# q and k of layers 1 to 3 made with tokens stationary and turned afterwards in 32 by 32 blocks

**Profiler page.** The page is one execution under the profiler, slowest core; times in us unless marked ns, Lnnn a source line. Parts: engine busy times, 40 slices in busy tenths (PEclk is TensorE's granted clock), DMA queues, the critical chain, the costliest instruction groups (busy, mean ns, idle before and its releaser), DMA issues.

```text
span 2507.2 us, 32901 instructions
## 1 busy us (share of the span) xinstructions
PE 2471.7 (99%) x13110; PEld 2120.8 (85%) x13110; DVE 1695.9 (68%) x2142; ACT 1213.5 (48%) x1637; POOL 41.4 (2%) x51
## 2 busy tenths in 40 slices
PE   8999999999999999999999999999999999999998
PEld 7898888888888887888888888888888878888786
DVE  5887865677877776666566666666665566666655
ACT  5557654544445445444444444444454454444543
POOL 1000000000000000000000000000000000000000
PEclk9999999999999999999999999999999999999999
DMA  7545445687777775887587677767745557677653
GB/s 242 162 136 160 142 138 192 202 263 254 237 223 241 273 249 184 259 264 243 165 258 255 197 247 240 231 211 254 249 135 185 193 172 228 222 226 222 204 194 137
DMA packets 336392, 531.92 MB, mean 212 GB/s; under 512 B 16376, under 2 KB 190784, under 8 KB 336112
## 3 DMA queue, kind: packets, MB, share of 16 engines
q1 hardware_dynamic: 335040, 526.06, 65.7%
q0 software_dynamic: 896, 3.20, 0.4%
q10 hardware_dynamic: 304, 0.57, 0.1%
HBM read 527.67 MB, written 2.10 MB: 211 GB/s over the span
## 4 chain that ended last, share of the span: by engine, by line
PE 63%; issue 30%; DVE 4%; ACT 2%; DMA 0%; POOL 0%; POOLq 0%; SPq 0%; DVEq 0%; ACTq 0%
PE proj L977 20%; PE proj L982 10%; PE proj L996 8%; PE proj L998 8%; PE proj L997 8%; DVE w_lo L1670 2%; PE att L1045 1%; ACT w_hi L1272 1%; PE att L1028 1%; PE att L1091 1%; PE att L1175 1%; DVE slot L1794 1%; PE proj L1003 1%; PE proj L1004 1%; PE proj L1005 0%
## 5 line engine op out<-in xcount | busy, mean ns | idle before, releaser
L1670 DVE TENSOR_TENSOR w_lo<-raw,w_hi 128x1024 fp32r<-128x1024 f32 x804 | 980.9, 1223 | 601.5 <-ACT w_hi L1272 598.7
L1272 ACT ACTIVATE w_hi<-raw 128x1024 fp32r<-128x1024 f32 x804 | 848.1, 1057 | 764.3 <-PE proj L982 410.5
L996 PE MATMUL proj<-w_hi,h 128*128 128x512 f32 (+1 forms) x1800 | 718.7, 399 | 4.6 <-DVE h L1806 3.7
L998 PE MATMUL proj<-w_hi,h 128*128 128x512 f32 (+1 forms) x1800 | 700.4, 389 | 0.0
L997 PE MATMUL proj<-w_lo,h 128*128 128x512 f32 (+1 forms) x1800 | 699.3, 388 | 0.0
L977 PE MATMUL proj<-h,w_hi 128*128 128x512 f32 x2688 | 683.5, 396 | 0.0
L977 PEld LDWEIGHTS proj<-h,w_hi 128*128 128x128 f32 x2688 | 484.1, 189 | 89.0 <-issue 1.4
L996 PEld LDWEIGHTS proj<-w_hi,h 128*128 128x128 f32 x1800 | 339.6, 189 | 72.3 <-issue 8.0
L998 PEld LDWEIGHTS proj<-w_hi,h 128*128 128x128 f32 x1800 | 338.8, 188 | 71.8
L997 PEld LDWEIGHTS proj<-w_lo,h 128*128 128x128 f32 x1800 | 339.7, 189 | 65.2 <-issue 1.0
L982 PEld LDWEIGHTS proj<-h,w_lo 128*128 128x128 f32 x2688 | 366.6, 190 | 26.9
(11 more groups left out here) (232 smaller groups left out, 1460.4 us busy)
## 6 DMA issues: line engine op xcount, KB each, us to landing
raw<-in_a_w_in SPq DMA_DIRECT2D x320, 512.0 KB, 4.6
raw<-in_mod_w SPq DMA_DIRECT2D x192, 512.0 KB, 4.2
raw<-in_w_in_odd SPq DMA_DIRECT2D x128, 512.0 KB, 4.5
raw<-in_b_w_in SPq DMA_DIRECT2D x128, 512.0 KB, 4.0
raw<-in_w_in_even SPq DMA_DIRECT2D x100, 512.0 KB, 3.7
raw<-in_w_out_even SPq DMA_DIRECT2D x32, 512.0 KB, 3.7
raw<-in_w_out_odd SPq DMA_DIRECT2D x32, 512.0 KB, 5.3
raw<-in_a_w_out SPq DMA_DIRECT2D x32, 512.0 KB, 4.1
```

The source lines that it names most:

```text
L996: pe.matmul(o, x_hi[:, xs], hi[:, kk, :], start=start, stop=False)
L998: done = pe.matmul(o, x_lo[:, xs], hi[:, kk, :], start=False, stop=stop)
L1272: act.activation(m.w_hi[u.n % SPLIT_N][:, 0:size], m.raw[i][:, 0:size], ACT.Copy).then_inc(s.hi_ready, 1)
L1670: dve.tensor_tensor(m.w_lo[ring][:, 0:size], m.raw[i][:, 0:size], m.w_hi[ring][:, 0:size].bitcast(F32), ALU.subtract).then_inc(s.lo_dve, 1)
```

**Starting point.**

- time, median of 3 (lowest, highest): 2510.06 us (2508.9, 2510.63)
- span of the profiled execution: 2507.2 us
- TensorE matmul busy: 2471.7 us (99%), 13110 matmuls
- TensorE weight load busy: 2120.8 us (85%), overlaps the matmuls
- VectorE busy: 1695.9 us (68%)
- ScalarE busy: 1213.5 us (48%)
- GpSimd busy: 41.4 us (2%)
- DMA: 531.92 MB, mean 212 GB/s

**Reference program.**

```python
# layer 1: w_in_odd (2048 x 8192): q, k, v, z      layer 3: b_w_in_2 (2048 x 8192): q, k, v, z
# layer 2: a_w_in_2 (2048 x 20480): three groups of q, k, v, then z
parts = jnp.split(h @ w_in, 3 * N_GROUPS + 1, axis=-1)
heads = lambda a: a.reshape(B, S, N_HEADS, HEAD_DIM)          # S = 256, 16 heads of 128
s = jnp.einsum('brnqhd,brnkhd->brnhqk', qb, kw) * (Dh ** -0.5)  # scores contract over the 128 features
p = jnp.exp(s - lse[..., None])
o = jnp.einsum('brnhqk,brnkhd->brnqhd', p, vw)
return o.reshape(B, S, BRANCH_WIDTH) * jax.nn.silu(parts[-1])
```

**Patch.** q and k of layers 1 to 3 become "turn" chunks: made like token chunks (h stationary, 512 weight columns streamed, in units of two k-tiles by 512 columns), 40 chunks of 512 columns in all (8 in layer 1, 24 in layer 2, 8 in layer 3). VectorE then transposes each 32 by 32 block of the 128 by 1024 result into a new tile `stage`, straight from PSUM in layers 2 and 3, in layer 1 from the slot into which ScalarE wrote it with the norm's scale. GpSimd copies the blocks from `stage` to the partition quarter in which they belong, 16 copies of 32 partitions by 256 elements, and waits for its own copies after every four. The scores read q and k from the new layout. One `stage` serves all chunks. For its room the ring of h buffers has 9 places where it had 10. In layers 1 and 3 the order within a group is q, k, v, where it was v, q, k.

```diff
-H_RING = PAIRS + 2
+H_RING = PAIRS + 1
...
+QUAD = 4
+TURN = UNIT // QUAD
...
 # layer 1 (layer 3 alike)
+        q = plan.chunk(1, 2, w, c0, "turn", "slot", slot=a, scaled=True, after_av=free)
+        k = plan.chunk(1, 2, w, D + c0, "turn", "slot", slot=a + 1, after_av=free)
         v = plan.chunk(1, 2, w, 2 * D + c0, "token", "slot", slot=a + 2, after_av=free)
-        q = plan.wide(1, 2, w, c0, slot=a, scale=float(P) ** -0.5, after_av=free)
-        k = plan.wide(1, 2, w, D + c0, slot=a + 1, after_av=free)
-        plan.run(v)
-        plan.run_wide(q)
-        plan.run_wide(k)
-        qkv.append((q[-1], k[-1], v))
+        for c in (q, k, v):
+            plan.run(c)
+        qkv.append((q, k, v))
...
-    done = [stick_items(plan, g, qkv[g][1].last + 2, 5) for g in range(4)]
+    done = [stick_items(plan, g, qkv[g][1].last + 7, 5) for g in range(4)]
...
 # layer 2
-            if k % 3 == 2:
-                c = plan.chunk(2, 4, w, k * D + g * CHUNK, "token", "slot", **place)
-                plan.run(c)
-            else:
-                both = plan.wide(2, 4, w, k * D + g * CHUNK, **place)
-                plan.run_wide(both)
-                c = both[-1]
+            c = plan.chunk(2, 4, w, k * D + g * CHUNK, "token" if k % 3 == 2 else "turn", "slot", **place)
+            plan.run(c)
...
 # PSUM of a turn chunk is free
+            elif b.turn_n and b.layer >= 2:
+                c.psum_sem, c.psum_n = s.stage_full, b.turn_n
...
 # TensorE
-        if c.form == "token":
+        if c.form in ("token", "turn"):
...
 # VectorE
+        elif kind == "evac" and it.chunk.turn_n:
+            c = it.chunk
+            src = m.proj[c.n % 2]
+            if c.layer < 2:
+                src = m.slots[c.slot]
+                w.wait_ge(s.evac_done, c.out_n)
+            w.wait_ge(s.unit_done, c.last + 1)
+            w.wait_ge(s.turned, c.turn_n - 1)
+            blocks = "p (b g j) -> p b g j"
+            dve.transpose(m.stage[:, :].rearrange("p (g b j) -> p b g j", g=QUAD, j=FOLD),
+                          src[:, :].rearrange(blocks, g=QUAD, j=FOLD)).then_inc(s.stage_full, 1)
...
 # GpSimd
+        elif kind == "turn":
+            c = it.chunk
+            w.wait_ge(s.stage_full, c.turn_n)
+            w.wait_ge(s.av_done, c.after_av)
+            w.wait_ge(s.pv_done, c.after_pv)
+            for turn in range(QUAD):
+                for a in range(QUAD):
+                    g = (a + turn) % QUAD
+                    src = m.stage[a * FOLD:(a + 1) * FOLD, g * TURN:(g + 1) * TURN].rearrange("p (b j) -> p b j", j=FOLD)
+                    done = pool.tensor_copy(m.turn_into(c, a)[g * FOLD:(g + 1) * FOLD, :, :], src)
+                    if a < QUAD - 1:
+                        done.then_inc(s.pool_step, own.one())
+                if turn < QUAD - 1:
+                    done.then_inc(s.pool_step, own.one())
+                    w.wait_ge(s.pool_step, own.n)
+                else:
+                    done.then_inc(s.turned, 1)
+                    w.wait_ge(s.pool_step, own.n)
+                    w.wait_ge(s.turned, c.turn_n)
```

More of the change, by code:

```diff
@@ L181 @@
     wide_n: int = 0
+    turn_n: int = 0
+    scaled: bool = False
     part: int = 0
@@ L231 @@
     count: int
-ORDER = ["rows", "squares", "split", "mod_start", "mod", "unit", "evac", "resid", "sum", "row", "gate", "mod_fold", "mod_cols",
+ORDER = ["rows", "squares", "split", "mod_start", "mod", "unit", "evac", "turn", "resid", "sum", "row", "gate", "mod_fold", "mod_cols",
          "xn", "hin", "pv", "av", "ho", "ho_copy", "ho_sum", "ho_norm", "ho_scale", "ex", "zp", "wm", "tr", "rc", "hout", "mod_gate", "hg_mm", "hg_cross", "keysT", "queryT", "kT_copy", "qT_copy",
@@ L528, in make_plan @@
         free = 64 + (g - 1) * HPC * TILES if g > 1 else 0
+        q = plan.chunk(3, 6, w, c0, "turn", "slot", slot=a, after_pv=free)
+        k = plan.chunk(3, 6, w, D + c0, "turn", "slot", slot=a + 1, after_pv=free)
         v = plan.chunk(3, 6, w, 2 * D + c0, "token", "slot", slot=a + 2, after_pv=free)
[L530 to L535, removed]
+        for c in (q, k, v):
+            plan.run(c)
+        qkv.append((q, k, v))
         for key, c in zip("qkv", qkv[-1]):
@@ L543, in make_plan @@
     plan.ready.update({(3, g): (qkv[g][1], qkv[g][2]) for g in range(4)})
-    done = [soft_items(plan, 3, g, qkv[g][1].last + 2, 2) for g in range(4)]
+    done = [soft_items(plan, 3, g, qkv[g][2].last + 2, 2) for g in range(4)]
     gated = gates(plan, zs, done)
@@ L559, in make_plan @@
             plan.at(c.last + 1, "evac", chunk=c)
+            if c.form == "turn":
+                plan.at(c.last + 1, "turn", chunk=c)
         else:
@@ L598, in number @@
                 c.wide_n = out_n["wide"] = out_n.get("wide", 0) + 1
-        if not c.feature_n or c.func == ACT.Silu:
+        if c.form == "turn":
+            out_n["turn"] = c.turn_n = out_n.get("turn", 0) + 1
+        if c.turn_n and c.layer >= 2:
+            pass
+        elif not c.feature_n or c.func == ACT.Silu:
             out_n[c.to] += 1
@@ L710, in __init__ @@
         self.slots = [sb(f"slot{i}", [P, TILES * CHUNK]) for i in range(SLOT_N)]
+        self.stage = sb("stage", [P, UNIT])
         self.mod_acc = sb("mod_acc", [P, D])
@@ L727, in __init__ @@
         self.power = sb("power", [P, TILES])
-        self.row_rstd = sb("row_rstd", [P, 2, TILES])
+        self.row_rstd = sb("row_rstd", [P, 3, TILES])
         self.hgrn_sums = sb("hgrn_sums", [P, 2, TILES * HPC])
@@ L766, in rstd, with query_rstd @@
         return self.row_rstd[:, 1, tile:tile + 1]
+    def query_rstd(self, tile):
+        return self.row_rstd[:, 2, tile:tile + 1]
     def lb(self, i):
@@ L782, in feature, with stationary, moving, turn_into @@
         return self.slots[i][:, :].rearrange("p (h n) -> p h n", h=HPC)
+    def stationary(self, i, h, tile):
+        return self.slots[i][:, :].rearrange("p (t h n) -> p t h n", t=TILES, h=HPC)[:, tile, h, :]
+    def moving(self, i, h):
+        return self.slots[i][:, :].rearrange("p (t h n) -> p t h n", t=TILES, h=HPC)[:, :, h, :]
+    def turn_into(self, c, a):
+        return self.slots[c.slot][:, :].rearrange("p (b a j) -> p b a j", a=QUAD, j=FOLD)[:, :, a, :]
     def keys(self):
@@ L851, in __init__ @@
         self.evac_feature = sem("evac_feature")
+        self.stage_full = sem("stage_full")
+        self.turned = sem("turned")
+        self.query_scale = sem("query_scale")
         self.wide_half = sem("wide_half")
@@ L1018, in tensor_qk @@
         return
-    w.wait_ge(s.evac_feature, plan.ready[it.layer, it.group][0].feature_n)
+    w.wait_ge(s.turned, plan.ready[it.layer, it.group][0].turn_n)
     h = it.head % HPC
-    own = slice(it.tile * P, (it.tile + 1) * P)
-    blocks = [(0, slice(0, keys), 0)]
+    own = slice(it.tile, it.tile + 1)
+    blocks = [(0, slice(0, it.tile + 1), 0)]
     if it.layer == 2:
[L1024 to L1028, removed]
+        blocks = [(0, slice(0, TILES), 0), (1, own, SEQ), (2, own, SEQ + P)]
+    for g, tiles, at in blocks:
+        q = m.stationary(plan.slot_of[it.layer, it.group, "q", g], h, it.tile)
+        k = m.moving(plan.slot_of[it.layer, it.group, "k", g], h)[:, tiles, :]
+        o = m.bank(it.banks[0], at, at + (tiles.stop - tiles.start) * P)
+        done = pe.matmul(o.rearrange("p (t n) -> p t n", n=P), q, k, start=True, stop=True)
     done.then_inc(s.qk_done, 1)
@@ L1052, in tensor_stick @@
     soft, plus, logsig, weights = m.stick(it)
-    q, k = (m.feature(plan.slot_of[1, it.group, key])[:, h, :] for key in "qk")
+    q = m.moving(plan.slot_of[1, it.group, "q"], h)
+    k = [m.stationary(plan.slot_of[1, it.group, "k"], h, tile) for tile in range(TILES)]
     v = m.token(plan.slot_of[1, it.group, "v"])[:, :, h * P:(h + 1) * P]
     if kind == "z":
[L1056 to L1059, removed]
+        w.wait_ge(s.turned, plan.ready[1, it.group][1].turn_n)
+        z = m.bank(it.banks[0], 0, 3 * P).rearrange("p (t n) -> p t n", n=P)
+        pe.matmul(z[:, 0:2, :], k[0], q, start=True, stop=True)
+        pe.matmul(z[:, 2, :], k[1], q[:, 1, :], start=True, stop=True).then_inc(s.z_done, 1)
     elif kind == "rc":
@@ L1292, in scalar_program @@
                 w.wait_ge(s.rstd_ready, c.layer + 1)
+                w.wait_ge(s.query_scale, 1 if c.scaled else 0)
                 for tile in range(TILES):
                     done = act.activation(m.token(c.slot)[:, tile, 0:c.width], ps[:, tile * CHUNK:tile * CHUNK + c.width],
-                                          c.func, scale=m.rstd(tile))
+                                          c.func, scale=m.query_rstd(tile) if c.scaled else m.rstd(tile))
                 done.then_inc(s.evac_done, 1)
@@ L1949, in gpsimd_program @@
             pool.tensor_tensor(m.row_rstd[:, 1, :], m.row_rstd[:, 0, :], m.power[:, :], ALU.pow).then_inc(s.rstd_ready, 1)
+            if it.layer == 1:
+                w.wait_ge(s.rstd_ready, 2)
```

(4 more changed lines are left out.)

**After the run.** Change in run time: -0.58%.

| | before | after |
|---|---|---|
| median | 2510.07 us (2508.9 to 2510.63, 4 runs) | 2494.59 us (2493.34 to 2495.73, 4 runs) |
| ratio | | 0.9942, 95% interval 0.993 to 0.9954 |
| span of the profiled execution | 2507.2 us | 2493.9 us |

The change makes the kernel 15.5 us faster, 0.62% by the medians (the ratio in the table, with its interval, gives 0.58%). The profiled execution of after is the slowest of its four, so the traces differ by 13.3 us.

What follows compares the result with a forecast made beforehand. The prediction took TensorE alone to bound the kernel where the change acts. From 2510.07 us before it took off 22.5 us, with nothing for later starts, and predicted 2,488 us, range 2,482 to 2,504.

Steps and rivals of the forecast that it cites:

- The main step: Where q and k are made, TensorE alone bounds; a unit takes 2.793 us in wide form, 2.723 us in token form.
- The size: 40 chunks of eight units of q and k change: 320 units x 0.070 us = 22.5 us less.
- I take nothing off for later starts: TensorE's starts: nothing subtracted from the gain for delay, as splits and PSUM keep the lead they had.
- VectorE's load hardly moves: Per changed chunk, VectorE gives up two additions and takes on one 128 by 1024 transpose of 1.24 us.
- GpSimd's copies: 16 copies per changed chunk at an estimated 0.3 to 0.6 us, so 5 to 10 us against eight units' 21.8 us.
- delays to VectorE: VectorE's splits, delayed by sharing SBUF with GpSimd's copies, should be absorbed by the lead of three units.
- The fear that copies would run at the rate of GpSimd's small addition: 14 us a copy, 230 us a chunk, VectorE's splits held, kernel above 9,000 us; chance of slower in all 0.11.

**Why the prediction was right, and where it fell short.**

- **The main step, that TensorE's time per unit of weights (512 KB) is what counts and differs between the forms, was right, and it is the cause of the result.** The kernel became 15.5 us faster because a unit of q or k is now 12 matmuls instead of 16 for the same 6144 columns: 2.72 us instead of 2.79. The prediction read the two times and gave no reason for the difference. The reason is the number of matmuls: with four of the twelve split in two again and nothing else undone, the unit took 2.789 us and the kernel 2512.35 us; all of the gain was gone. What is stationary and how the result leaves PSUM make no difference beyond 0.7 us in the 1756 us in which q, k, v and z of layers 1 to 3 are made. Four more matmuls cost 0.07 us here, 17 ns each. The Trainium skill ("TensorE: Matmul & The Clock Gate", section "Back-to-back issue gap") gives an isolated gap of N/2.4 + 2.5 ns, by which four more would cost 10 ns, an estimate from that page. The traces here show 70 ns, and they decide.
- **The size, 320 units times 0.070 us = 22.5 us, was too large by 4 us.** The three in-projections (the stretches in which q, k, v and z of layers 1 to 3 are made) gave 1.9, 12.8 and 3.8 us, 18.5 together, where their 8, 24 and 8 chunks of q and k (eight units each) would have given 4.5, 13.5 and 4.5. In layer 2 the changed chunks themselves gave 13.4 us, as forecast (22.3 to 21.76 us where no attention matmuls stand among them); 0.96 us were lost in the first v chunk, where the granted clock was 0.94 and had been 0.98. In layer 1, TensorE got three new waits, 1.3 us in all (0.8 for an h, 0.3 issue, 0.2 for GpSimd's last copy), in a group order that starts the attention items three units earlier. The rest of the shortfall lies in chunks with attention matmuls among them, where the smaller number saves less. In layer 3 the first group, whose q and k chunks have none, saved 1.1 us as forecast and the three others 0.9 us each. Splitting four of the twelve matmuls of a unit again cost 0.53 us in a chunk without attention matmuls, but 3.0 us for the eight chunks of layer 1 instead of 4.2. Why it is less there stays open.
- **"I take nothing off for later starts, since splits and PSUM have the same lead as before" is the step that failed.** It put this term at nothing. It looked at splits and PSUM, but not at the h buffers (they hold the stationary operand of the projections), although the first line of the diff took one of the ten away. That moved one transposition in layer 0 from unit 79 into unit 93, onto PSUM bank 3 ahead of an attention matmul that uses it. TensorE stood for 1.88 us and then ran at half clock for 3.4 us: 4.2 us in units 88 to 95. The kernel before with only that ring took 3.4 us more than before; the changed kernel with that one transposition in bank 2 took 2489.4 us, and the eight units 32.2 instead of 36.0 us. Together with the 4 us above and 1.1 us up to unit 87 of the profiled execution, a stretch that varies from run to run, this is the distance between 22.5 us and the 13.3 us by which the spans differ.
- **VectorE's load hardly moves: right**, 1695.9 to 1703.0 us.
- **GpSimd's copies, forecast at 0.3 to 0.6 us each and 5 to 10 us a chunk, take longer**: 12.9 us a chunk in the mean, 9.0 to 15.5. The size of a copy by itself was right: the 276 of 640 that had no `w_lo` or `mod_acc` of VectorE beside them took 388 to 404 ns. What the forecast left out is that a copy is itself held up by VectorE: it named only delays to VectorE. The other 364 took 1021 ns in the mean, often just short of 1.3 us, about one VectorE instruction. A chunk's copies still fit in the 21.8 us of eight units. The fear that copies would run at the rate of GpSimd's small addition (16 elements in 900 ns) was unfounded: one copy moves 256 elements a partition. VectorE loses little: `w_lo` took 1269 ns beside a copy and 1223 otherwise, `mod_acc` 1416 and 1279. The clash costs no time that shows: with a quarter of the copies `w_lo` took 1225 ns in the mean instead of 1235, and the in-projection of layer 2 took 955.9 us instead of 955.8. The Trainium skill ("SBUF — State Buffer", section "Who interferes with whom") says that a VectorE instruction with two SBUF inputs contends with a GpSimd instruction that reads SBUF. The trace agrees: both instructions that grew have two, and the three transposes of `mod_acc` (one input) that ran beside a copy took 1236 ns against 1239.

The rows below are of the changed kernel: all copies (shortest, median, longest in ns), one chunk's copies after an idle of 8.3 us, then two single copies of that chunk, the first during a `w_lo` and the second alone:

```profile
L2001 POOL COPY slot<-stage x640: 388/399/1484, 492.6 to 2285.1; 32x256 f32<-32x256 f32 x160
...
1049.24 13.45 POOL L2001 COPY slot<-stage 32x256 f32<-32x256 f32 x16 [8.30 <-DVE stage L1714]
...
1049.42 1.29 DVE L1697 TENSOR_TENSOR w_lo<-raw,w_hi 128x1024 fp32r<-128x1024 f32 x1 [0.33 <-ACT w_hi L1298]
1049.70 1.28 POOL L2001 COPY slot<-stage 32x256 f32<-32x256 f32 x1
...
1054.16 0.40 POOL L2001 COPY slot<-stage 32x256 f32<-32x256 f32 x1
```

**What to carry to other kernels.**

Where TensorE is busy throughout, count matmuls as well as columns: the same 6144 columns took 2.79 us in sixteen matmuls and 2.72 us in twelve. Moving the layout change out of the streaming form and onto engines with idle time cost next to nothing here: GpSimd's part fitted between two chunks, 9.0 to 15.5 of 21.8 us, and twelve of the sixteen copies of a chunk cost 0.4 us of the whole kernel or less. Work on GpSimd is to be sized with VectorE's instructions beside it: a copy took 0.40 us alone and 1.02 us in the mean beside them. When a change takes a buffer away to make room, follow every item of the schedule that the buffer released, also in stages that the change does not touch, and look at which PSUM bank it now shares: one transposition on the wrong bank cost 3.8 us of a gain of 18.5.

**What the runs showed of the hardware.**

- The stop of TensorE of 1.9 us in units 88 to 95 was followed by 3.4 us at 1.2 GHz in all four traces that have the stop (granted clock 0.58 over the 4 us after it in the changed kernel); in the two without it the clock stayed at 1.00 there. At half clock 3.4 us lose 1.7 us, about as much as the stop itself. Not every stop does this: one of 1.84 us near 20 us was followed by such a stretch in five traces (granted clock 0.79 from 20 to 28 us) and in the sixth by none (1.00).
- GpSimd's copy of 32 partitions by 256 f32 elements took 0.40 us alone and 1.02 us in the mean beside VectorE's `w_lo` or `mod_acc` (two SBUF inputs each), which themselves grew by 46 and 137 ns. With four copies a chunk instead of sixteen, the four took 1.75 to 4.6 us by what VectorE did meanwhile.
- Two matmuls of 256 columns instead of one of 512, on the same stationary operand, took 17 ns longer from start to start. Each has a weight load of its own in the trace; whether the load or the matmul itself costs the time, no run told apart.
